# Scan decays from summed log-decay rows spread by DMA, in a hybrid SSD and mLSTM trunk on 8 cores

**Profiler page.** The page is one execution under the profiler, slowest core; times in us unless marked ns, Lnnn a source line. Parts: engine busy times, 40 slices in busy tenths (PEclk is TensorE's granted clock), DMA queues, the critical chain, the costliest instruction groups (busy, mean ns, idle before and its releaser), DMA issues. The chain is left out here.

```text
span 1032.8 us, 14956 instructions; the slowest of 8 cores (1022.4 to 1032.8 us)
## 1 busy us (share of the span) xinstructions
PE 907.9 (88%) x5761; PEld 796.4 (77%) x5765; DVE 540.8 (52%) x912; ACT 425.7 (41%) x853; POOL 207.8 (20%) x212
## 2 busy tenths in 40 slices
PE   4599999989989999999957887599669798999997
PEld 2278999968989999888845666478569697898885
DVE  2534367673023343201014785426665857999997
ACT  4353332322135544202113331334565447777674
POOL 0400000000000111101034562033224520111111
PEclk9799999989998999999989888858869989999998
DMA  8732554454465667514137601740045334676660
GB/s 268 254 122 89 168 165 123 150 190 160 139 217 155 206 214 227 164 51 128 41 85 214 184 1 29 213 146 1 1 145 187 123 123 163 202 230 231 219 242 24
DMA packets 63254, 154.77 MB, mean 150 GB/s; under 512 B 6032, under 2 KB 29728, under 8 KB 62496
## 3 DMA queue, kind: packets, MB, share of 16 engines
q1 hardware_dynamic: 57488, 132.91, 41.2%
q0 software_dynamic: 5696, 20.91, 5.2%
HBM read 133.50 MB, written 20.30 MB: 149 GB/s over the span
## 5 line engine op out<-in xcount | busy, mean ns | idle before, releaser
L992 DVE TENSOR_TENSOR wl<-raw,wh 128x1024 fp32r<-128x1024 f32 x58 | 70.9, 1225 | 188.9 <-ACT wh L876 188.7
L269 PE MATMUL acc<-uh,wh 128*128 128x274 f32 (+3 forms) x616 | 164.9, 322 | 2.4 <-issue 2.4
L269 PE MATMUL acc<-uh,wl 128*128 128x274 f32 (+3 forms) x616 | 162.9, 319 | 0.0
L269 PE MATMUL acc<-ul,wh 128*128 128x274 f32 (+3 forms) x616 | 162.6, 319 | 0.0
L269 PEld LDWEIGHTS acc<-uh,wh 128*128 128x128 f32 x616 | 115.1, 192 | 16.9 <-issue 16.8
L269 PEld LDWEIGHTS acc<-ul,wh 128*128 128x128 f32 x616 | 116.0, 191 | 0.0
L269 PEld LDWEIGHTS acc<-uh,wl 128*128 128x128 f32 x616 | 115.5, 191 | 0.0
L876 ACT ACTIVATE wh<-raw 128x1024 fp32r<-128x1024 f32 x58 | 61.4, 1060 | 113.1 <-DMA raw<-in_w_in_ch 105.2
L2580 PE MATMUL acc_o<-a_hi,wh_o 128*128 128x274 f32 x192 | 59.7, 311 | 13.1 <-DVE a_lo L2606 11.0
L3012 DVE SCALAR_TENSOR_TENSOR y<-gp,par,y 128x128 f32<-128x128 f32 (+1 forms) x176 | 66.9, 388 | 3.5 <-ACT gp L2904 1.7
L2580 PE MATMUL acc_o<-a_hi,wl_o 128*128 128x274 f32 x192 | 57.5, 300 | 0.0
(11 more groups left out here) (431 smaller groups left out, 1957.0 us busy)
## 6 DMA issues: line engine op xcount, KB each, us to landing
raw<-in_w_in_ch SPq DMA_DIRECT2D x53, 512.0 KB, 5.6
raw_u<-in_w_up SPq DMA_DIRECT2D x44, 512.0 KB, 4.8
raw<-in_w_ada SPq DMA_DIRECT2D x38, 512.0 KB, 6.5
raw<-in_w_o SPq DMA_DIRECT2D x24, 512.0 KB, 4.0
raw_d<-in_w_down SPq DMA_DIRECT2D x22, 512.0 KB, 4.8
scr_xbc<-branch POOLq DMA_DIRECT2D x10, 576.0 KB, 8.6
raw<-scr_xbc SPq DMA_DIRECT2D x9, 640.0 KB, 6.8
wa<-in_w_ada SPq DMA_DIRECT2D x10, 512.0 KB, 10.5
```

Of the source, the lines that this page charges most:

```text
L269: ins = pe.matmul(acc[:, bank, 0:n], w, act[:, kt, t0:t0 + n], start=(kt == 0 and s), stop=(last_k and e))
L992: dve.tensor_tensor(lo, w, hi.bitcast(F32), ALU.subtract).then_inc(lo_done, 1)
```

**Old kernel.**

- time, median of 3 runs: 1033.31 us (1031.02 to 1033.97)
- profiled execution: 1034.57 us
- its span, slowest core (6): 1032.8 us (cores 1022.4 to 1032.8)
- granted clock by core: 0.923 to 0.939
- busy share: TensorE, VectorE, ScalarE, GpSimd: 88%, 52%, 41%, 20%
- `ssd_forward`, first to last instruction of VectorE: 565 to 636 us
- `mlstm_forward`, the same: 669 to 757 us
- ScalarE idle ahead of the first instruction of `ssd_forward` and of `mlstm_forward`: 7.37 us and 11.61 us
- `ssd_forward`, first exponential of the first latent unit to VectorE's last weighting of the scores: 586.4 to 628.2 us
- last matrix product, last VectorE instruction of the FFN: end at 1022.5 and 1029.9 us

**Reference program.**

```python
# SSD: decay from token s to token t of a chunk
acum = jnp.cumsum(dtc * A, axis=2)
decay = jnp.exp(jnp.where(mask, acum_h[..., :, None] - acum_h[..., None, :], -jnp.inf))
scores = jnp.einsum('bcthn,bcshn->bchts', Cc, Bc) * decay
y_diag = jnp.einsum('bchts,bcshp->bcthp', scores, xdt)
# mLSTM: weight of token s for token t, and of the state before the chunk
log_d = jnp.where(mask, bcum[..., :, None] - bcum[..., None, :] + ig[..., None, :], -jnp.inf)
w_intra = jnp.exp(log_d - m_t[..., None])
w_inter = jnp.exp(log_inter - m_t)
s_qk = jnp.einsum('bcthk,bcshk->bchts', qc, kc) * w_intra
num = jnp.einsum('bchts,bcshv->bchtv', s_qk, vc) + w_inter[..., None] * jnp.einsum('bcthk,bchvk->bchtv', qc, Cs)
```

**Patch.** Instead of making each decay exponent with matrix products, the input projection now sums the log decays along the rows on VectorE (one scan per chunk and direction). It stores these rows in DRAM, and turns a second version of them (less the input gate for the mLSTM) into per-token columns, `lim`. The forward stages load a head's row spread over all 128 partitions by DMA, a ring of three units ahead. ScalarE takes Relu(lim - row) head by head and then Exp with scale -1. The SSD unit now has an exponential for each direction. Masking moves into the scores: in the mLSTM VectorE makes two masked copies of each score tile. The weight of the state before the chunk, `inter`, comes by DMA too, and its product with the queries moves from VectorE to GpSimd. Stage ends use a semaphore-only barrier and leave out GpSimd's drain. At the end of the FFN the two steps of the final scale, on GpSimd and then on VectorE or ScalarE, become one VectorE instruction for each half. The buffer of z is shared with a later gate buffer.

```diff
 def clear_sems(nc, first=0):
 
     nc.clear_and_free_semaphores(OPEN[first:])
-    nc.all_engine_barrier()
+    nc.all_engine_barrier(sem_only=True)
...
+            sp.wait_ge(lines_done, 1)
+            for c in range(1, NC):
+                sp.dma_start(scr["lines"][c - 1], line_row[:, c * C:(c + 1) * C]).then_inc(lines_stored, 16)
+            sp.wait_ge(inter_done, 1)
+            for c in range(1, NC):
+                sp.dma_start(scr["inter"][c - 1], row["w"][ML, Q + c * C:Q + (c + 1) * C]).then_inc(lines_stored, 16)
+            sp.wait_ge(picked_done, 1)
+            sp.dma_start(scr["lines0"][0], picked[:, :]).then_inc(lines_stored, 16)
...
+                if name == "lines":
+                    pe.wait_ge(lines_done, 1)
+                    for c in range(NC):
+                        pe.transpose(tok[:, c, :], limit_row[:, c * C:(c + 1) * C], idn)
+                    m = pe.transpose(tok[:, NC, :], line_row[:, 0:C], idn)
...
+                if step == "lines":
+                    act.wait_ge(tok_done, i - G0)
+                    act.activation(row["w"][ML, Q:OUTER], row["w"][ML, Q:OUTER], ACT.Exp).then_inc(inter_done, 1)
+                    act.activation(context_line[:, :], tok[:, NC, :], ACT.Copy).then_inc(tok_out, 1)
...
-                dve.tensor_scalar(g["negm"][ML, :], MM, -1.0, None, ALU.mult).then_inc(rows_done, 1)
+                dve.sem_inc(rows_done, 1)
+                yield
+
+
+                for c in range(NC):
+                    t = slice(c * C, (c + 1) * C)
+                    gc = G2[:, t]
+                    rlink.put(dve.tensor_tensor_scan(sums[:, t], gc, gc, 0.0, ALU.add, ALU.min))
+                    rlink.put(dve.tensor_tensor_scan(back[:, t][:, ::-1], gc[:, ::-1], gc[:, ::-1], 0.0, ALU.add, ALU.min))
+                    if c < NC - 1:
+                        yield
+                rlink.sync()
+                rlink(dve.tensor_scalar(sums[:, :], sums[:, :], fw48, None, ALU.mult))
+                rlink(dve.scalar_tensor_tensor(out=sums[:, :], in0=back, scalar=bw48, in1=sums[:, :], op0=ALU.mult,
+                                               op1=ALU.add))
+                yield
+                rlink.put(dve.tensor_copy(line_row[SSD, :], sums[SSD, :]))
+                rlink.put(dve.tensor_copy(limit_row[SSD, :], sums[SSD, :]))
+                rlink.put(dve.tensor_tensor(line_row[ML, :], sums[ML, :], MM, ALU.subtract))
+                rlink(dve.tensor_tensor(limit_row[ML, :], sums[ML, :], ig[:, 0:Q], ALU.subtract))
+                dve.tensor_tensor(row["w"][ML, Q:OUTER], sums[ML, :], row["d"][ML, 0:Q], ALU.add).then_inc(lines_done, 1)
...
+                if step == "lines":
+                    dve.wait_ge(tok_done, i - G0)
+                    dve.wait_ge(tok_out, i - G0)
+                    dve.tensor_copy(g["lim"][:, :, :], tok[:, 0:NC, :]).then_inc(tok_out, 1)
...
+def over_rows(x, n):
+    return spread(x.unsqueeze(0), [n] + list(x.shape))
+
+
+def load_line(sp, scr, f, u):
+
+    c, q, n = u // SG, u % SG, u - SG
+    for d in range(2):
+        sp.dma_start(f["line"][:, n % LINE_RING, d, :, :],
+                     over_rows(scr["lines"][c - 1][d * SH + q * HG:d * SH + (q + 1) * HG, :], P)
+                     ).then_inc(f["line_in"][n % LINE_RING], 16)
...
+            for u in range(SG + LINE_RING, U):
+                sp.wait_ge(clamped, u - LINE_RING + 1)
+                load_line(sp, scr, f, u)
...
-                if u >= 2:
-                    pool.wait_ge(arg_done, u - 1)
-                n = queries(c)
-                hs = [P, HG, n]
-                if u == 0:
-                    pool.wait_ge(split_lo, 1)
-                for part_, dec in enumerate((dh[:, c, q * HG:(q + 1) * HG].bitcast(F32), dl[:, c, q * HG:(q + 1) * HG])):
-                    m = pool.tensor_tensor(rmf[:, u % 2, part_, :, 0:n], spread(dec.unsqueeze(2), hs),
-                                           spread(query_mask(k, "le", c).unsqueeze(1), hs), ALU.mult)
-                m.then_inc(rmf_ready, 1)
...
-                    pe.wait_ge(rmf_ready, u + 1)
-                    pe.wait_ge(rmb_ready, u + 1)
-                    if u >= 2:
-                        pe.wait_ge(exp_done, u - 1)
-                    n = queries(c)
-                    for part_ in range(2):
-                        pe.matmul(arg[:, u % 2, :, 0:n], after[:, :], rmf[:, u % 2, part_, :, 0:n], start=(part_ == 0),
-                                  stop=False)
-                    m = pe.matmul(arg[:, u % 2, :, 0:n], const(k, "lt"), rmb[:, u % 2, :, 0:n], start=False, stop=True)
-                    m.then_inc(arg_done, 1)
...
-            def backward_decay(u):
+            def clamp(u):
+                c, q, n = u // SG, u % SG, queries(u // SG)
+                if u == 0:
+                    act.wait_ge(f["line0_in"], 16)
+                elif c:
+                    act.wait_ge(f["line_in"][(u - SG) % LINE_RING], 32 * ((u - SG) // LINE_RING + 1))
                 if u >= 2:
-                    act.wait_ge(arg_done, u - 1)
-                for i in range(HG):
-                    j = SH + (u % SG) * HG + i
-                    m = act.activation(rmb[:, u % 2, i, 0:queries(u // SG)], query_mask(k, "ge", u // SG), ACT.Copy,
-                                       scale=g["dec"][:, u // SG, j:j + 1])
-                m.then_inc(rmb_ready, 1)
-
-            act.activation(dh[:, :, :], g["dec"][:, :, 0:SH], ACT.Copy).then_inc(split_hi, 1)
-            act.activation(after[:, :], const(k, "gt"), ACT.Copy).then_inc(after_ready, 1)
+                    act.wait_ge(exp_done, u - 1)
+                for d in range(2):
+                    for i in range(HG):
+                        j = d * SH + q * HG + i
+                        line = f["line"][:, (u - SG) % LINE_RING, d, i, :] if c else f["line0"][:, j, :]
+                        m = act.activation(diff[:, u % 2, d, i, 0:n], line, ACT.Relu, bias=g["lim"][:, c, j:j + 1],
+                                           scale=-1.0)
+                m.then_inc(clamped, 1)
...
             for u in range(STEPS):
                 c, r = u // SG, u % SG
                 if u + 1 < U:
-                    backward_decay(u + 1)
+                    clamp(u + 1)
                 if u < U:
-                    act.wait_ge(arg_done, u + 1)
+                    n = queries(c)
+                    act.wait_ge(clamped, u + 1)
                     if u >= 2:
                         act.wait_ge(wm_done, u - 1)
-                    act.activation(e[:, u % 2, :, 0:queries(c)], arg[:, u % 2, :, 0:queries(c)], ACT.Exp).then_inc(exp_done, 1)
+                    act.activation(e[:, u % 2, :, :, 0:n], diff[:, u % 2, :, :, 0:n], ACT.Exp, scale=-1.0).then_inc(exp_done, 1)
...
-                        m = dve.tensor_tensor(wm[:, u % 2, d, :, 0:n], e[:, u % 2, :, 0:n],
+                        m = dve.tensor_tensor(wm[:, u % 2, d, :, 0:n], e[:, u % 2, d, :, 0:n],
                                               spread(s2[:, d, r, 0:n].unsqueeze(1), [P, HG, n]), ALU.mult)
...
+            for c in range(1, NC):
+                for half in range(2):
+                    sp.dma_start(f["inter"][64 * half:64 * half + 64, c - 1, :, :],
+                                 over_rows(scr["inter"][c - 1][half:16:2, :], 64)).then_inc(f["inter_in"][c - 1], 16)
...
+                    if r < 2:
+                        if c >= 1:
+                            if r == 0:
+                                pool.wait_ge(f["inter_in"][c - 1], 32)
+                                pool.wait_ge(qm_ready, 2 * (c + 1))
+                            if c >= 2:
+                                pool.wait_ge(num_done, 2 * (4 * (c - 1) + 2 + r) + 2)
+                            for half in range(2):
+                                m = pool.tensor_tensor(qw[:, r, half, :, :], qm[:, c % 2, half, :, :],
+                                                       f["inter"][:, c - 1, 4 * r:4 * r + 4, :], ALU.mult)
+                            m.then_inc(qw_done, 1)
...
-                    if r < 2 and c >= 1:
-                        n = 2 * (c - 1) + r
-                        if n:
-                            pe.wait_ge(qw_done, n + 2)
-                        for hp in range(4):
-                            m = pe.matmul(qb[:, hp, :], selq[ML, 4 * r + hp, :], wir[ML, c * C:(c + 1) * C],
-                                          start=True, stop=True, skip_group_check=True)
-                        m.then_inc(qb_done, 1)
-                    pe.wait_ge(lm_ready, w + 1)
-                    if w >= 2:
-                        pe.wait_ge(exp_done, w - 1)
-
-                    for q in range(2):
-                        pe.matmul(arg[:, w % 2, :, 0:nq], after[:, d, :], lm[:, w % 2, q, :, 0:nq], start=(q == 0),
-                                  stop=False, skip_group_check=True)
-                    heads = slice(8 * d + 4 * hg, 8 * d + 4 * hg + 4)
-                    if c == 0:
```

(139 more changed lines are left out.)

168 lines of the change are left out of this document (63 added, 105 removed).

**Effect.** The kernel now needs 1.3% less time.

The changed kernel takes 1019.62 us (median of 4 runs, 1017.99 to 1022.15) against 1032.16 us for the kernel before in the runs beside it. The ratio is 0.9872, with a 95% interval of 0.9849 to 0.9894: faster by 1.3%, about 13 us, where 37 us were forecast. The slowest core of the profiled execution is now core 4, with a span of 1018.4 us.

The account below looks back on a forecast made before the run. It took ScalarE and VectorE, near 46 us busy with in-order waits, to bound mlstm_forward, and ScalarE to be fullest in ssd_forward. Gains of 20, 13, 3 and 1 us sum to 37 us: likeliest 996 us, range 980 to 1016.

Parts of the forecast that it names:

- The direction: Whole kernel: chances given as faster 0.93, same 0.02, slower 0.05.
- the gain of the mLSTM stage: mlstm_forward: about 66 us instead of 88, a gain of 20 us, part of it in the shorter start.
- that of the FFN's end: End of the FFN: a gain of 1 us.
- the two states stages: ssd_states and mlstm_states: no term in the prediction; the balance lists their forecast change as 0.
- whether the spread rows would arrive in time for their units: Latent units: if rows land more slowly than consumed, each waits some 5 us more and the kernel takes 1040 us.
- The SSD forward stage: ssd_forward: some 54 us where the stretch lasts 67 us now, a gain of 13 us.
- ScalarE, at 41 us, as the fullest engine: ssd_forward: ScalarE becomes the fullest engine, filling about 41 of some 54 us.
- ScalarE's new work: ssd_forward: 96 one-head clamps about 27 us and doubled exponentials 11 us, in place of 13.6 and 5.7 us.
- where 700 was forecast: ssd_forward: VectorE's product wm falls from 1056 ns in the mean to about 700, saving some 9 us.
- the forecast's reason: mlstm_forward: ScalarE waits longest, 31.3 us, for the exponent TensorE sums in PSUM; those products leave TensorE.
- Stage ends: Ends of all stages: a gain of 3 us in all.
- The extra row sums in the projection: Projection: VectorE's extra row sums run beside TensorE and should cost nothing.

**Why the prediction missed: two stages it had not charged, and an SSD stage bound elsewhere.**

The forecast was a gain of 37 us; the kernel gained 13 us (ratio 0.9872), and its spans fell by 14.1 us in the mean of the cores. The direction, the gain of the mLSTM stage and that of the FFN's end were right. The sum failed mainly in two terms.

**The main cause: result stores behind the new loads.** The forecast charged nothing to the two states stages, and asked only whether the spread rows would arrive in time for their units. They did: ScalarE's clamps waited 0.6 us for them in the whole SSD stage. But the first rows are loaded in the stage before, by the same sync engine that issues the store of the final states, and ahead of it. The stage ends when that store has landed. In the SSD the seven transfers of rows, 1.8 MB, took the sync engine 7.7 us to issue. The store was issued 8.8 us later than before (29.8 in place of 21.0 us after the stage's first evacuation, mean of the cores), and the next stage started 15 us after VectorE's last sum, where it had been 2 us. `ssd_states` grew from 33.1 to 44.2 us and `mlstm_states` from 32.5 to 36.0: 14.6 us lost, over half of the missing gain. With both stores issued ahead of the latent chunks' rows and of the large loads behind them, and nothing else changed, the stages took 33.6 and 28.9 us and the kernel 0.9698 of the time before.

Most of the loss is the later issue, and not a longer way through the queue. The wait for the store grew only from 10.7 to 12.2 us in the SSD, and in the mLSTM, where the store was issued 7.8 us later, the wait fell from 10.8 to 7.9 us. For that smaller part in the SSD the order in the queue is a possible reason. The Trainium skill states in *DMA: Bandwidth & Descriptors*, section "Queues, rings and completion order", that descriptors are taken in ring order, and a completion count lands only after the engine's earlier writes. The SSD's 1.5 us would agree with it; the mLSTM shows no such cost.

The step that failed is the question asked of the loads. "Do they land before they are used?" is one; "what is issued behind them, and who waits for that?" is the other, and the row to ask it of was already in the profile before: there the sync engine waited 10.9 us for each of these stores on the slowest core.

**The SSD forward stage gained 3.2 us, not 13.** The forecast took ScalarE, at 41 us, as the fullest engine, and 54 us as the length, with no row behind the 13 us between the two. ScalarE's new work came out as forecast (26.3 us of clamps against 27, 9.7 us of exponentials against 11), but in 67 us of the stage it was busy for 38.5, VectorE for 42.3 and TensorE for 50.3. The forecast had no figure for TensorE. The exponent's products in the SSD stage before were these:

```profile
L1607 PE MATMUL arg<-rmb,con 128*128 128x512 f32 (+1 forms) x24 | 10.4, 518 | 0.0
L1605 PE MATMUL arg<-rmf,after_s 128*128 128x512 f32 (+1 forms) x24 | 8.2, 428 | 0.0
```

Without them TensorE's 55.6 us would have come to about 37 at the old clock, an estimate by subtraction. The other products took longer at the granted clock of 0.70 in place of 0.86.

With the eight clamps of a unit replaced by one, ScalarE lost 10 us of work, the stage stayed at 69.8 us, and ScalarE's wait for VectorE rose from 9.7 to 18.4 us. So the step that failed is the bound: it was not ScalarE. With VectorE's weighting computed for one direction alone (5.8 us less of it), the latent part shortened by 4.3 us, and a higher clock of TensorE shortened its tail (below). So VectorE and TensorE bound the units in turn: in the program the weighting of the scores, the product with the values, and the sums of that product follow one another.

By parts of the stage, as means of the cores:

- Start, up to the first latent weighting: 22.4 us before, 22.0 after. The exponent was not what this part waited for. The first weighting comes 8.1 us after ScalarE's first copy of the queries (`cm`) in both traces, right behind VectorE's update of the carried state. Before:

```profile
571.48 1.39 DVE L1729 TENSOR_TENSOR snap<-snap,dbc 64x512 f32<-64x512 f32 x2
...
572.13 0.23 ACT L1680 ACTIVATE e<-arg 128x72 f32<-128x72 f32 x1 [2.94 <-PE arg L1607]
...
572.91 0.69 DVE L1732 TENSOR_TENSOR snap<-snap,s_chunk 128x512 f32<-128x512 f32 x1
...
573.52 1.01 DVE L1765 TENSOR_TENSOR wm<-e,s 128x72 f32<-128x72 f32 x4
```

After:

```profile
573.60 0.91 ACT L1712 ACTIVATE cm<-bc,con 128x256 f32<-128x256 f32 x2 [19.53 <-PEq L1348]
574.41 3.30 ACT L1727 ACTIVATE diff_s<-line_s,lim 128x18 f32<-128x18 f32 x16
...
579.02 0.32 ACT L1742 ACTIVATE e<-diff_s 128x144 f32<-128x144 f32 x1
...
579.70 1.39 DVE L1788 TENSOR_TENSOR snap<-snap,dbc 64x512 f32<-64x512 f32 x2
...
581.13 0.69 DVE L1791 TENSOR_TENSOR snap<-snap,s_chunk 128x512 f32<-128x512 f32 x1
...
581.74 0.66 DVE L1824 TENSOR_TENSOR wm<-e,s 128x72 f32<-128x72 f32 x4
```

The exponential had ended 1.2 us ahead of the weighting before, and 2.4 us after. The small clamps have their price (16 of 18 columns took 3.30 us, 0.21 us each, where eight of 128 columns took 2.45 us, 0.31 us each), but here it is hidden. The first latent weighting starts in both traces behind VectorE's sum `t`, which took 0.69 us before and 2.17 us after, where it ran beside a product of GpSimd. Its exponential had by then been done for 5.7 us. No run varied this chain of VectorE.

- Middle, four latent units: 26.9 to 21.1 us. Here the gain came, through VectorE, whose weightings no longer run beside GpSimd's mask products: 1056 ns in the mean before, 740 after, where 700 was forecast. Over all cores a latent weighting beside an instruction of GpSimd took 1.48 us before, and one without took 0.69 us; 11 of the 16 of a core ran beside one before, 4 of 16 after.

- Tail: 21.9 to 25.0 us, a loss that the forecast did not have. The granted clock of this part fell from 0.94 to 0.62, between full speed and half speed (2.4 and 1.2 GHz). The same 16 products take 2.00 us in the kernel before and 3.68 after, as TensorE's timelines show, first before, then after:

```profile
628.22 2.00 PE L1625 MATMUL yd<-xdt,wm 128*128 128x64 f32 x16 [0.51 <-DVE wm L1765]
```

```profile
628.39 3.68 PE L1681 MATMUL yd<-xdt,wm 128*128 128x64 f32 x16 [1.80 <-DVE wm L1824]
```

The exponent's products had kept TensorE busy while it waited for VectorE. With idle products put back into every unit, with no use for the result, the tail went from 25.0 us at 0.62 to 22.1 us at 0.93. With them in the last five units alone, in the kernel with the stores first, it went from 24.1 us at 0.68 to 22.2 us at 0.92. So taking these products from TensorE cost 2 to 3 us in the tail, in the products that stayed. This agrees with the Trainium skill, *TensorE: Matmul & The Clock Gate*, Part 1, which says that the gate sets the rate by how busy the engine has been.

**What was right.** `mlstm_forward` was to gain 20 us and gained 19.7: 8.2 us of it ahead of the first latent weighting (21.9 to 13.7 us) and 10.9 us from there to the last one (41.3 to 30.4). Before, ScalarE's exponentials had waited 18.1 us in all for TensorE's sums, and the clamps that feed them now waited for nothing (0.0 us). This fits the forecast's reason, that the chain from TensorE's sums to ScalarE was the bound; no run varied this stage, so the reason is argued and not shown. The end of the FFN was to give 1 us and gave 1.3.

**What was small.** Stage ends were to give 3 us and gave 6: with the full barrier and the drain put back the kernel was slower by that, and nearly all of it lies at the end of the projection, where the gap is 10.8 us with them and 4.3 without. The extra row sums in the projection were to cost nothing; the projection's end came 2.0 us later, and still does with the old stage ends. But with the same projection it came between 519.8 and 522.9 us in the traces of the six experiments, against 518.0 in the one trace of the kernel before, so the size is uncertain. Which instruction it is was not tried.

The terms add up: -19.7 - 3.2 - 6.5 - 1.3 - 0.1 + 11.1 + 3.5 + 2.0 = -14.2 us, against 14.1 us by the spans.

**What to carry to other kernels.**

When a change adds loads, look for what the same engine issues behind them, count the time that the issues themselves take, and ask who waits on what comes last: a store that closes a stage belongs ahead of the prefetches for the next one, here for 18 us. Busy time summed for one engine does not give the length of a stage whose engines hand work to one another in small units. Take some of the supposed bound's work away: if it only waits longer, the bound is elsewhere. Work removed from TensorE in such a stage can lower its clock, so price the products that stay at the lower rate as well.

**What the runs showed of the hardware.**

- Two extra products of 128x512 float32 per unit, 24 in the stage, cost nothing in the sum: the stage took 69.7 us in place of 70.2. Its start grew by 3.1 us, and its middle and tail, whose granted clock rose from 0.80 to 1.00 and from 0.62 to 0.93, shrank by 3.5 us.
- The drain of GpSimd together with the full barrier cost 6.5 us at the end of the projection, the stage in which GpSimd issues the stores; none of the stretches behind it grew by more than 0.3 us.
- Rows spread over 128 partitions from 2 KB of DRAM, 256 KB a transfer, landed in 5.2 us in the median of 16, about as loads of that size from distinct addresses did (kc, 5.0 us before). The six that were issued one behind another in `ssd_states` took 12.7 us in the median.
- The sync engine took 6.10 us to issue six of these transfers in `ssd_states`, and 1.38 us for three in `mlstm_states`: a row of prefetches delays what the same engine issues next, before any byte of it moves.
- VectorE's weighting of 128x512 float32 took 0.69 us alone and 1.48 us where it overlapped an instruction of GpSimd (means of 40 and 88 of them, kernel before).
